# A recurrent layer's inversion: grams back to back, and other work moved between the inversion's steps

**Profile.** The page is one execution under the profiler, slowest core; times in us unless marked ns, Lnnn a source line. Parts: engine busy times, 40 slices in busy tenths (PEclk is TensorE's granted clock), DMA queues, the critical chain, the costliest instruction groups (busy, mean ns, idle before and its releaser), DMA issues.

```text
span 1525.3 us, 23240 instructions
## 1 busy us (share of the span) xinstructions
PE 1466.5 (96%) x9817; PEld 1328.4 (87%) x9817; DVE 887.4 (58%) x1161; ACT 737.3 (48%) x1036; POOL 92.6 (6%) x122
## 2 busy tenths in 40 slices
PE   7999999999999999996998999999999998999997
PEld 5888879998799988996986999879998797789986
DVE  4766656555555556784447555565555665665554
ACT  4755545444444444875113544444444466454442
POOL 3001000000000001001111000000000112300000
PEclk9999999999999999998999999999999999999999
DMA  9645537666576564631003765656656562275661
GB/s 298 229 140 177 194 104 225 183 192 193 163 216 188 179 206 152 186 127 42 1 1 127 231 184 177 210 177 206 190 184 208 168 190 71 70 234 168 206 193 69
DMA packets 121607, 254.06 MB, mean 167 GB/s; under 512 B 8040, under 2 KB 33824, under 8 KB 121248
## 3 DMA queue, kind: packets, MB, share of 16 engines
q1 hardware_dynamic: 117344, 237.60, 49.7%
q0 software_dynamic: 4160, 14.99, 3.1%
HBM read 251.50 MB, written 1.05 MB: 166 GB/s over the span
## 4 chain that ended last, share of the span: by engine, by line
PE 86%; DVE 7%; ACT 4%; DMA 1%; issue 1%; POOL 0%; SPq 0%; ACTq 0%; DVEq 0%
PE ps L1770 84%; DVE wl L1103 2%; ACT wh L548 1%; PE ps L1868 1%; ACT bsa L558 1%; DVE xl L1111 1%; PE ps L2206 1%; DVE st L1120 1%; DVE bsw L1111 1%; PE ps L1889 0%; DMA raw<-in_w_in 0%; ACT xh L555 0%; DMA raw<-in_w_xo 0%; DVE xres L1173 0%; POOL st L396 0%
## 5 line engine op out<-in xcount | busy, mean ns | idle before, releaser
L1103 DVE TENSOR_TENSOR wl<-raw,wh 128x1024 fp32r<-128x1024 f32 x426 | 518.3, 1226 | 413.4 <-ACT wh L548 411.8
L548 ACT ACTIVATE wh<-raw 128x1024 fp32r<-128x1024 f32 x426 | 447.0, 1058 | 427.2 <-PE ps L1770 378.4
L1770 PE MATMUL ps<-xh,wh 128*128 128x256 f32 x1792 | 504.8, 282 | 1.7 <-DVE xl L1111 1.7
L1770 PE MATMUL ps<-xl,wh 128*128 128x256 f32 x1792 | 502.4, 280 | 0.0
L1770 PE MATMUL ps<-xh,wl 128*128 128x256 f32 x1792 | 502.0, 280 | 0.0
L1770 PEld LDWEIGHTS ps<-xh,wh 128*128 128x128 f32 x1792 | 338.6, 189 | 5.0 <-DVE xl L1111 2.4
L1770 PEld LDWEIGHTS ps<-xl,wh 128*128 128x128 f32 x1792 | 338.7, 189 | 0.3
L1770 PEld LDWEIGHTS ps<-xh,wl 128*128 128x128 f32 x1792 | 338.7, 189 | 0.0
L1770 PE MATMUL ps<-wh,fhh 128*128 128x512 f32 x368 | 143.3, 390 | 0.0
L1770 PE MATMUL ps<-wl,fhh 128*128 128x512 f32 x368 | 143.3, 389 | 0.0
L1770 PE MATMUL ps<-wh,fhl 128*128 128x512 f32 x368 | 143.3, 389 | 0.0
(11 more groups left out here) (386 smaller groups left out, 1651.3 us busy)
## 6 DMA issues: line engine op xcount, KB each, us to landing
raw<-in_ffn_w_gate SPq DMA_DIRECT2D x88, 512.0 KB, 3.9
raw<-in_ffn_w_up SPq DMA_DIRECT2D x88, 512.0 KB, 3.8
raw<-in_ffn_w_down SPq DMA_DIRECT2D x88, 512.0 KB, 3.7
raw<-in_w_out SPq DMA_DIRECT2D x24, 512.0 KB, 3.5
raw<-in_w_gate SPq DMA_DIRECT2D x22, 512.0 KB, 3.8
raw<-in_w_up SPq DMA_DIRECT2D x22, 512.0 KB, 3.9
raw<-in_w_down SPq DMA_DIRECT2D x22, 512.0 KB, 3.5
raw<-in_rwkv_w_in SPq DMA_DIRECT2D x22, 512.0 KB, 4.6
```

What stands on the lines that cost most here:

```text
L548: act.activation(slot(0, i), raw[:, i % NR, :], ACT.Copy).then_inc(act_done.new(("hi", i)), 1)
L1103: dve.tensor_tensor(slot(1, i), raw[:, i % NR, :], slot(0, i).bitcast(F32), ALU.subtract).then_inc(dve_done.new(("lo", i)), 1)
L1770: return pe.matmul(o, l, r, start=start, stop=stop, skip_group_check=True)
```

**Starting point.**

| | before |
|---|---|
| median of 3 runs | 1527.05 us (1526.3 to 1529.57) |
| profiled execution | 1526.75 us, span 1525.3 us |
| TensorE busy | 1466.5 us, 96% of the span |
| VectorE busy | 887.4 us, 58% |
| ScalarE busy | 737.3 us, 48% |
| GpSimd busy | 92.6 us, 6% |
| chain that ended last | PE 86%, DVE 7%, ACT 4%, DMA 1% |

**Task.**

```python
def rwkv7_mix(z_in, ...):
    z = token_shift(z_in, mu)
    ...
    def step(state, inp):
        r_t, w_t, k_t, v_t, kk_t, b_t = inp
        sa = jnp.einsum('bhij,bhj->bhi', state, kk_t)
        state = (state * w_t[:, :, None, :] - sa[..., :, None] * b_t[..., None, :]
                 + v_t[..., :, None] * k_t[..., None, :])
        return state, jnp.einsum('bhij,bhj->bhi', state, r_t)
    ...
    bonus = jnp.sum(r * k * r_k, axis=-1, keepdims=True) * v
    y = (out + bonus.reshape(bsz, seq, c)) * g

def memory_attention(mq, mem_k, mem_v):
    q = split_heads(mq)
    scores = jnp.einsum('bhsd,bhmd->bhsm', q, mem_k).astype(jnp.float32) / math.sqrt(HEAD_DIM)
    p = jax.nn.softmax(scores, axis=-1).astype(mq.dtype)
    return merge_heads(jnp.einsum('bhsm,bhmd->bhsd', p, mem_v))

# in second_block, the recurrent layer
        proj = x @ rwkv_w_in[j]
        mix = rwkv7_mix(proj[..., :RWKV_SHIFT], ...)
        mq = proj[..., RWKV_SHIFT:]
        heads = jnp.concatenate([mix, memory_attention(mq, mem_k, mem_v)], axis=-1)
        x = layer_norm(ALPHA * x + heads @ w_out[i], ln_g[i, 1], ln_b[i, 1])
```

**Modification.** The first two grams are issued together, and the third after one unit of the projection. VectorE's substitution runs with one low part in it (the last of the projection); the low parts of the next matrix, `wo0`, go to steps 7 to 12 of the inversion, the high parts to steps 3, 4, 5, 6, 9 and 10. The strip copies into `XI` are halved between ScalarE and VectorE. The bonus, the products with the decay and the memory attention's shares, transposes and products go into the inversion's steps; the shares move from ScalarE to VectorE, and the attention's scores take four banks.

```diff
+FILL = {1: [("pT", 0)], 2: [("pT", 1), ("two", 0)], 3: [("two", 1), ("pT", 2)], 4: [("pT", 3), ("two", 2)],
+        5: [("two", 3), ("nb_t", 0)], 6: [("nb_t", 1), ("kh_t", 0)], 7: [("kh_t", 1), ("bv", 0)], 8: [("bv", 1), ("bv", 2)],
+        15: [("x_start", 0)], 16: [("x_start", 1)]}
+FILL.update({9 + i: [("gram_b", i // 2, i % 2)] for i in range(6)})
...
# ScalarE
             z_in(4, 0)
+            rows_of(0)
+            rows_of(1)
             hi_to(after("rw", 1536, 0))
+            rows_of(2)
+            hi_to(after("rw", 1536, 1))
             act.wait_ge(*dve_done.by("zt", 4))
             for c in range(6):
                 copy(BV[:, c, :], Rr[:, c, :], "rk", c, scale=V("rwkv_r_k_2", c))
...
             z_in(16, 0)
-            hi_to(after("rw", 2560))
+            act.wait_ge(*dve_done.by("inverse_by_row"))
+            act.wait_ge(*pool_done.by("xi0"))
+            for i in range(4):
+                copy(*inverse_in(0, i), "xi", 0, i)
...
-            shares(0)
-            shares(1)
...
             for i in range(NI + 2):
                 if i < NI:
                     act.wait_ge(*pe_done.by("xt", i))
+                    if i == 2:
+                        act.wait_ge(*dve_done.by("xi", 1, 3))
                     copy(TI[i % 3], four(i % 2), "ti", i)
+                if i == 0:
+                    one("r", 0)
+                    one("r", 1)
+                elif i < 3:
+                    one("r", i + 1)
...
+                if i in (3, 4, 5, 6, 9, 10):
+                    hi_to(min(after("rw", 2560), split[0] + 1))
...
# VectorE
             gram_a(0)
             gram_a(1)
-            lo_to(after("rw", 1536, 1))
+            lo_to(after("rw", 512, 1))
+            z_in(4)
             gram_a(2)
...
-            for j in range(5):
+            for j in range(3):
                 substitute(j)
-            lo_to(after("rw", 1536, 3))
+            lo_to(after("rw", 1536, 1))
+            for j in range(3, 15):
+                substitute(j)
+            dve.wait_ge(*dve_done.by("inverse", 14))
+            dve.transpose(inverse_by_row.rearrange("p (m i) -> p i m", i=32), inverse).then_inc(dve_done.new(("inverse_by_row",)), 1)
...
+            for i in range(4):
+                dve.tensor_copy(*inverse_in(1, i)).then_inc(dve_done.new(("xi", 1, i)), 1)
             z_in(12)
             z_in(14)
...
             for i in range(NI + 2):
...
+                if i < 2:
+                    one_x(i + 2)
+                if i < 4:
+                    shares("r", i)
+                elif i == 4:
...
+                    tt(BV[:, :, :], BV[:, :, :], Kk[:, :, :], ALU.mult, "bonus")
+                elif i == 5:
...
+                    tt(Kk[:, :, :], Kk[:, :, :], w1, ALU.mult, "kh")
+                elif i == 6:
+                    tt(twelve(Rr), twelve(Rr), decay[:, :, 1:P + 1], ALU.mult, "r")
+                elif i < 13:
+                    lo_to(min(after("rw", 2560), split[0] + 1))
...
# TensorE
             gram_a(0)
+            pe.wait_ge(*dve_done.by("u", 2))
+            gram_a(1)
             pe.wait_ge(*act_done.by("z", 2))
             for j in w_chunk("rw", 1536, xh, xl, (2, 3)):
                 if j == 0:
-                    pe.wait_ge(*dve_done.by("u", 2))
-                    gram_a(1)
-                elif j == 1:
                     pe.wait_ge(*dve_done.by("gram", 0, 1))
                     gram_a(2)
...
-            pe.wait_ge(*act_done.by("mqT"))
             pe.wait_ge(*dve_done.by("gram", 2, 1))
-            ones("r", 0)
             pe.wait_ge(*dve_done.by("zt", 16))
             for q in range(2):
                 tiles_turned("v_t0", Vv, 0, q, q)
+            pe.wait_ge(*act_done.by("mqT"))
+            ones("r", 0)
+            ones("r", 2)
...
```

More of the change, by code:

```diff
@@ L50 @@
 NV = sum(n for _, n in VROWS)
-FILL = [("nb_t", 0), ("nb_t", 1), ("kh_t", 0), ("kh_t", 1)] + [("bv", q) for q in range(3)]
-FILL += [("gram_b", g, par) for g in range(3) for par in range(2)] + [("x_start", 0), ("x_start", 1)]
-FILL = {i + 2: f for i, f in enumerate(FILL)}
+FILL = {1: [("pT", 0)], 2: [("pT", 1), ("two", 0)], 3: [("two", 1), ("pT", 2)], 4: [("pT", 3), ("two", 2)],
+        5: [("two", 3), ("nb_t", 0)], 6: [("nb_t", 1), ("kh_t", 0)], 7: [("kh_t", 1), ("bv", 0)], 8: [("bv", 1), ("bv", 2)],
+        15: [("x_start", 0)], 16: [("x_start", 1)]}
+FILL.update({9 + i: [("gram_b", i // 2, i % 2)] for i in range(6)})
 class Steps:
@@ L223, in in_halves @@
             return bass.AP(a.tensor, a.offset + at_, [list(a.ap[0]), [16 * 32 + 16, 2], list(rows_), list(cols_)])
-        places = (gb[:, 0, :], gb[:, 1, :], junk)
+        places = (gb[:, 1, :], junk, gb[:, 0, :])
         TI = [a[:, 0:512].rearrange("p (m t) -> p m t", t=P) for a in places]
@@ L328, in build_program @@
         MEMS = {"x": (256 ** -0.5, wide_q, wide_v, pbx, pTx, (4, 5), (4, 5), (2, 3)),
-                "r": (0.125, half_q(mqT), half_v, rpb, rpT, (6, 7), (6, 4), (7, 5)),
+                "r": (0.125, half_q(mqT), half_v, rpb, rpT, (6, 7, 4, 5), (6, 7), (6, 7)),
                 "s": (0.125, half_q(smq), half_v, spb, spT, (6, 7), (0, 1), (0, 1))}
@@ L357, in build_program @@
         RW_OF = {n0 // P + 2 * q: n0 for n0, n in RW for q in range(n // T)}
+        inverse_in = lambda ck, i: (XI[strip[i], 12 * ck:12 * ck + 12, strip[i]],
+                                    inverse_by_row[strip[i], :].rearrange("p (m i) -> p m i", i=32)[:, 12 * ck:12 * ck + 12, :])
         level = lambda i: (3 + i // 6, i % 6)
@@ L464, in pool_program @@
             pool.memset(XI, 0.0).then_inc(pool_done.new(("xi0",)), 1)
-            pool.wait_ge(*dve_done.by("kh"))
+            pool.wait_ge(*dve_done.by("r"))
+            pool.memset(BM[0][:, :, :], 0.0).then_inc(pool_done.new(("bm0",)), 1)
             pool.wait_ge(*act_done.by("two", "r", 3))
-            pool.memset(BM[0][:, :, :], 0.0).then_inc(pool_done.new(("bm0",)), 1)
             pool.memset(MR[0][:, :, :], 0.0).then_inc(pool_done.new(("mr0",)), 1)
@@ L882, in act_program @@
                 copy(BV[:, c, :], Rr[:, c, :], "rk", c, scale=V("rwkv_r_k_2", c))
[L883 to L888, removed]
             z_in(12, 2)
             z_in(14, 3)
-            hi_to(after("rw", 2048))
             z_in(16, 0)
-            hi_to(after("rw", 2560))
+            act.wait_ge(*dve_done.by("inverse_by_row"))
+            act.wait_ge(*pool_done.by("xi0"))
+            for i in range(4):
+                copy(*inverse_in(0, i), "xi", 0, i)
             act.wait_ge(*pe_done.by("ps", "rw", 2560))
@@ L907, in u_of @@
                 copy(wide(Us[ck], q), ps[(2 if ck else 6) + q][:, 0:P * NB[q]], "u", ck, q)
[L909 to L915, removed]
             for q in range(2):
@@ L939, in act_program @@
                     act.wait_ge(*pe_done.by("xt", i))
+                    if i == 2:
+                        act.wait_ge(*dve_done.by("xi", 1, 3))
                     copy(TI[i % 3], four(i % 2), "ti", i)
[L941 to L947, removed]
+                if i == 0:
[3 more added lines that the diff above has]
+                    one("r", i + 1)
+                for name, *to in FILL.get(i, ()):
+                    if name == "two":
+                        two("r", *to)
+                    elif name == "pT":
+                        turned_p("r", *to)
+                    elif name == "nb_t":
+                        turned("nb_t", *to, 6 + to[0], NB[to[0]], nbT)
+                    elif name == "kh_t":
+                        turned("kh_t", *to, 6 + to[0], NB[to[0]], khT)
+                    elif name == "x_start":
+                        x_start(*to)
+                if i in (3, 4, 5, 6, 9, 10):
+                    hi_to(min(after("rw", 2560), split[0] + 1))
                 if i >= NI:
@@ L1518, in dve_program @@
             z_in(2)
-            lo_to(after("rw", 512, 1))
-            z_in(4)
-            lo_to(after("rw", 1536, 0))
             def gram_a(g):
@@ L1543, in one_x @@
                 dve.wait_ge(*pe_done.by("one", "r", h))
-                reduce(mem_st(h, 0), pair(banks[h % 2]), ALU.max, "mx", "r", h)
+                reduce(mem_st(h, 0), pair(banks[h]), ALU.max, "mx", "r", h)
                 dve.wait_ge(*dve_done.by("mx", "r", h))
                 ts(mem_st(h, 2), mem_st(h, 0), -0.125, None, ALU.mult, ALU.bypass, "nm", "r", h)
-            def one_p(h):
-                dve.wait_ge(*act_done.by("e", "r", h, 1))
-                dve.reciprocal(mem_st(h, 6), mem_st(h, 4)).then_inc(dve_done.new(("rc", "r", h)), 1)
             def inv_a(i):
@@ L1582, in dve_program @@
             gram_a(1)
-            lo_to(after("rw", 1536, 1))
+            lo_to(after("rw", 512, 1))
+            z_in(4)
             gram_a(2)
[L1585 to L1588, removed]
+            lo_to(after("rw", 1536, 0))
             dve.wait_ge(*pool_done.by("unit"))
@@ L1594, in dve_program @@
             dve.wait_ge(*dve_done.by("by_tile"))
-            for j in range(5):
+            for j in range(3):
```

(90 more changed lines are left out.)

**Predicted.** TensorE was taken as the limit before and inside the inversion, waiting between them. A 20 us earlier start, less 5 us moved work and 1.5 us new waits, gained about 13.5 us: 1513.5 us, range 1509.5 to 1519.

**Outcome.** Faster: a run takes 1.0% less time than it did.

| | before | after |
|---|---|---|
| median of 4 runs | 1527.78 us (1526.3 to 1529.57) | 1511.85 us (1511.36 to 1513.25) |
| profiled execution | 1526.75 us, span 1525.3 us | 1511.64 us, span 1510.2 us |
| first gram to the read-out of the stage (`rym`) | 658.41 to 776.08: 117.67 us | 658.25 to 761.30: 103.05 us |
| TensorE busy in this stretch | 102.65 us | 99.93 us |
| TensorE busy over the span | 1466.5 us, 96% | 1464.8 us, 97% |

The ratio is 0.9897, with a 95% interval of 0.9885 to 0.991: 15.9 us less by the medians, 15.1 us by the spans. The third line of the table is VectorE's subtraction that ends the stage, counted from TensorE's first gram. The stage alone gives 14.6 us. In front of it and behind it little moved (1525.3 - 776.08 = 749.2 us behind it before, 1510.2 - 761.30 = 748.9 us after).

The account below looks back on a forecast made before the run.

Parts of the forecast that it names:

- VectorE's substitution ends as the projection does: Before the inversion: substitution starts when the third gram is read; its shift additions end near 685 us, with the last projection.
- The inversion starts about 20 us earlier: Between projection and inversion: v's transposes directly follow the projection, so TensorE starts the inversion about 20 us sooner.
- The attention's work costs its full time inside the inversion, 5 us, and new waits 1.5 us: Inside the inversion, where TensorE is packed: moved work costs about 5 us, hand-overs in the first steps 1.5 us.
- Low parts, bonus and decay products fit into VectorE's gaps: In the inversion's steps: this moved work fits VectorE's idle gaps; no cost was set for it.
- The other side: In the inversion: in-order VectorE work delays each of eighteen steps by 0.9 us, giving 1529 us; no separate chance stated.
- About 2.8 us of the gap's busy time is only slowness: TensorE at 690 to 710 us: granted clocks 0.61 and 0.70 make 2.8 us of its busy time mere slowness.

**Why the prediction was right, and which terms were off.**

**The main cause.** TensorE, which bounds this part of the kernel, waited 13.45 us between the projection and the inversion; after the change it waits 1.57 us. The 11.9 us saved are most of the 14.6 us by which the stage from the first gram (the products of keys) to its read-out shrank. The other 2.7 us are TensorE's busy time, which fell from 102.65 to 99.93 us; about 1.9 us of it is matrix work that ran at a lowered clock behind the wait before and does not now. The medians moved by 15.9 us, from 1527.78 to 1511.85. Two chains of small work had filled the wait, and each move pays for itself. With the grams, VectorE's substitution, the next matrix's parts and the bonus put back where they were, and the attention still among the inversion's steps, the kernel took 1521.47 us and the stage 9.3 us more; with the attention alone put back ahead of the inversion it took 1520.05 us and the stage 6.0 us more.

**VectorE's substitution ends as the projection does: right.** The forecast put the transpose ahead of the substitution at about 668 us and the last shift addition behind it near 685; they came at 667.63 and 685.03 us. Counted from the first gram, the substitution's closing transpose came 13.8 us sooner (21.23 instead of 35.02 us). Of this, 6.3 us were won before the first transpose (9.38 instead of 15.69 us), by the grams back to back and by less other work among them; with all of that put back it was 15.95 us again. With the next matrix's high and low parts alone put back between the substitution's steps, the closing transpose came 4.2 us later, v's transposes on TensorE, which need the shift additions, 5.2 us later, and the kernel took 1520.36 us. TensorE first uses these parts some 70 to 105 us later (its first product with that matrix was at 776.86 us before), but VectorE works in order, so each of them that stood ahead of the substitution or within it (1.22 us) delayed it.

**The inversion starts about 20 us earlier: 21.1 us** from the first gram, 51.42 us before and 30.34 us after.

**The attention's work costs its full time inside the inversion, 5 us, and new waits 1.5 us: right in sum, by luck.** The stretch from the inversion's first step to step 9, the first with a gram, grew from 21.84 to 28.30 us. That is 6.46 us for both, against 6.5 forecast. But only 0.76 us of it is a wait, for the first shares, and the work is 5.7 us: one term was 0.7 us too high, the other 0.7 us too low. 21.1 - 6.46 gives the stage's 14.6 us, against 13.5 forecast; the term of the sum that made the difference is the earlier start, by 1.1 us.

**Low parts, bonus and decay products fit into VectorE's gaps: right.** A step with a gram takes 2.82 + 0.58 us with a low part in it, as it did without one. With the next matrix's parts put back in front, and only one low part left in these steps, the stretch up to step 9 took the same 28.30 us. The other side, steps longer by 0.9 us each, did not come (eighteen times 0.9 is 16.2 us, which on 1513.5 gives 1529.7 us and not 1529).

**About 2.8 us of the gap's busy time is only slowness: too high, and not all of it a gain.** The forecast took the granted clock of two windows, 0.61 and 0.70, for all the work in them. The 1.14 us of work in the first window were scores that ran at full speed, before the clock fell: the same scores took 1.13 us where the clock stayed at 1.00. In the second window the first transposes and products took 1.97 and 3.03 us instead of 1.09 and 1.99. So the slowness was 1.9 us. This was measured with ten extra products given to the kernel before, to keep TensorE at work in the gap. The inversion then started only about 1.0 us sooner, as the faster transposes waited for ScalarE's copies (the time fell from 1528.28 to 1526.16 us, by 0.04 to 0.23%, of which the stage shows 0.95 us). Slowness that another engine's wait covers is not a gain.

**What stays open.** The early grams were not tried alone. Putting back the grams, the substitution, the next matrix's parts and the bonus costs 9.3 us of the stage, and the next matrix's parts alone 7.6 us, so about 1.7 us are left for the grams' order and the bonus together; but the two runs also differ in where the shift additions stand, so this is not a price of the grams. Nor does a run show where the last 0.8 us of the 2.7 us of busy time went.

**What to carry to other kernels.**

On an engine that works in order, look at what stands ahead of the work that another engine waits for, and move whatever is not yet needed to where that engine has gaps; here 1.22 us pieces needed much later, put back in front, cost 7.6 of the 14.6 us that the stage had gained. When two chains fill one gap of the engine that bounds the kernel, try each alone: here the gain of 14.6 us left 5.3 us when only the attention moved and 8.6 us when only the substitution did. And price a gap as its length plus, where packed work stands behind it, the slow restart of that work; take that slowness from the instructions and not from the clock of a whole window.

**What the runs showed of the hardware that was not expected.**

In these runs a gap of TensorE cost more than its length. With 5.93 us of idling ahead of v's transposes, six transposes and the attention's scores took 1.51 and 3.73 us; with 0.77 us of idling they took 0.85 and 2.00 us. With 5.56 us of idling ahead of the inversion, its four transposes took 0.85 us in the second step at a granted clock of 0.50, and 0.44 us at 1.00 without the gap: half speed, 1.2 instead of 2.4 GHz, for work that had no other wait. So a delay of 5.2 us grew to 7.6 us. In the kernel before, the clock granted while TensorE idled from 695 to 701 us was 0.50 as well. The Trainium skill, page "TensorE: Matmul & The Clock Gate", Part 1, says that "the default state is throttled, and activity releases the throttle". The runs here agree: ten products whose results nobody reads, put into the gap, kept the granted clock at 1.00 where it had been 0.61 and 0.70.

The granted clock of a window counts its idle time too. The window from 690 to 700 us before had 0.61 and held 1.14 us of work, but 1.00 was granted while that work ran, and it took 1.13 us in the kernel whose clock stayed at 1.00.
